# Half of a depthwise convolution as products of diagonal matrices on TensorE, ahead of the products of the modulation panels

**Trace summary.** One profiled execution on the slowest core, in us unless ns is written; L12 is line 12 of the kernel. 1 busy time (PEld: TensorE's weight loads), 2 busy tenths in 40 slices (PEclk: granted clock), 3 DMA queues, 4 the chain that ended last, 5 costly groups with the idle time before them and its releaser, 6 DMA issues.

```text
span 3118.3 us, 29798 instructions
## 1 busy us (share of the span) xinstructions
PE 2559.1 (82%) x11662; PEld 1376.8 (44%) x11662; DVE 897.6 (29%) x1732; ACT 314.7 (10%) x708; POOL 152.1 (5%) x140
## 2 busy tenths in 40 slices
PE   6977995878777479688878679658987999989999
PEld 3434653222222245333323257435654864446844
DVE  1673434101010354310101023663332210372201
ACT  2122111000000211100000011011001000111000
POOL 0540000000000000000000001100000000000000
PEclk8986586999998676798999989667677999999999
DMA  8397105999998430599999841010002434323432
GB/s 302 108 366 235 48 27 240 411 428 428 428 428 356 165 135 36 209 418 428 427 428 428 359 169 68 8 53 1 1 1 78 162 135 162 117 76 132 162 135 94
DMA packets 142612, 654.33 MB, mean 210 GB/s; under 512 B 8368, under 2 KB 24880, under 8 KB 117808
## 3 DMA queue, kind: packets, MB, share of 16 engines
q1 hardware_dynamic: 130704, 609.96, 49.2%
q0 software_dynamic: 6336, 23.07, 1.9%
q10 hardware_dynamic: 5472, 19.93, 1.6%
HBM read 619.38 MB, written 33.55 MB: 209 GB/s over the span
## 4 chain that ended last, share of the span: by engine, by line
PE 67%; DMA 17%; DVE 9%; issue 4%; ACT 2%; SPq 1%; DVEq 0%; POOL 0%; ACTq 0%; POOLq 0%
PE bank L294 64%; DMA big<-in_ex_down 13%; DMA big<-in_mod_w 2%; PE bank L641 1%; DVE big L297 1%; DMA big<-in_ex_gate 1%; PE bank L1357 1%; DVE big L477 1%; DVE big L743 0%; PE bank L782 0%; DMA big<-results,bigi 0%; DMA big<-h_rows,bigi 0%; SPq L248 0%; ACT big L901 0%; DVE big L2085 0%
## 5 line engine op out<-in xcount | busy, mean ns | idle before, releaser
L294 PE MATMUL bank<-big 128*32 128x512 f32 (+13 forms) x10662 | 2393.5, 540 | 432.0 <-issue 168.2
L294 PEld LDWEIGHTS bank<-big 128*32 128x32 f32 (+5 forms) x10662 | 1241.8, 172 | 1498.9 <-issue 1260.8
L1526 DVE COPY big<-bank 128x512 f32<-128x512 f32 x32 | 22.1, 692 | 556.8 <-PE bank L1378 556.8
L297 DVE SCALAR_TENSOR_TENSOR big<-big 128x512 f32<-128x512 f32 (+5 forms) x141 | 126.0, 949 | 73.8 <-ACTq L279 72.1
L1518 DVE TENSOR_TENSOR big<-big,bank 128x512 f32<-128x512 f32 x32 | 34.7, 1085 | 330.7 <-PE bank L294 330.7
L1580 ACT ACTIVATE big<-bank 128x512 f32<-128x512 f32 x64 | 34.7, 594 | 643.6 <-PE bank L294 643.6
L595 DVE TENSOR_TENSOR big<-big,bank 128x512 f32<-128x512 f32 x16 | 11.0, 687 | 275.4 <-PE bank L294 275.4
L467 PE MATMUL bank<-big 128*128 128x128 f32 x176 | 32.5, 350 | 65.1 <-DVEq L279 64.2
L2262 DVE TENSOR_SCALAR big<-bank 128x256 f32<-128x256 f32 x64 | 27.2, 425 | 164.6 <-PE bank L294 164.6
L467 PEld LDWEIGHTS bank<-big 128*128 128x128 f32 x176 | 27.1, 183 | 68.9 <-DVEq L279 67.1
L1573 ACT ACTIVATE big<-bank 128x512 f32<-128x512 f32 x32 | 19.1, 597 | 372.5 <-PE bank L294 372.5
(11 more groups left out here) (256 smaller groups left out, 1067.1 us busy)
## 6 DMA issues: line engine op xcount, KB each, us to landing
big<-in_ex_gate SPq DMA_DIRECT2D x64, 2048.0 KB, 18.4
big<-in_ex_up SPq DMA_DIRECT2D x64, 2048.0 KB, 19.2
big<-in_ex_down SPq DMA_DIRECT2D x64, 2048.0 KB, 19.4
big<-in_mod_w SPq DMA_DIRECT2D x24, 2048.0 KB, 17.5
big<-in_w_up SPq DMA_DIRECT2D x16, 2048.0 KB, 8.9
big<-in_w_down SPq DMA_DIRECT2D x16, 2048.0 KB, 7.8
results<-big ACTq DMA_DIRECT2D x32, 512.0 KB, 10.2
big<-in_w_in_ar SPq DMA_DIRECT2D x7, 2048.0 KB, 8.0
```

The costliest lines, as they stand in the source:

```text
L294: return pe.matmul(out, lhsT, rhs, start=start, stop=stop, skip_group_check=True)
L297: return dve.scalar_tensor_tensor(out=out, in0=in0, scalar=scalar, in1=in1, op0=op0, op1=op1)
```

**Timings so far.**

- time, median of 3 runs: 3114.89 us (3113.69 to 3115.03)
- the profiled execution: time, span: 3120.09 us, 3118.3 us
- TensorE (PE) busy, share of the span: 2559.1 us, 82%
- VectorE (DVE) busy: 897.6 us, 29%
- ScalarE (ACT) busy: 314.7 us, 10%
- GpSimd (POOL) busy: 152.1 us, 5%
- mean granted TensorE clock: 0.852
- read from HBM: 619.38 MB

**Task.**

```python
D_MODEL, SEQ, CTX_LEN, B_WIDTH, CONV_WIDTH = 1024, 256, 256, 512, 31
...
mod = jax.nn.silu(c) @ mod_w[i] + mod_b[i]          # mod_w: (2, 1024, 6144), one row c
modc = jax.nn.silu(c_ctx) @ mod_w[i] + mod_b[i]
sh1, sc1, g1, sh2, sc2, g2 = jnp.split(mod[:, None, :], 6, axis=-1)
...
def _conv_module(u, conv_w, conv_b, ln_g, ln_b):
    a, gate = jnp.split(u, 2, axis=-1)
    glu = a * jax.nn.sigmoid(gate)
    y = lax.conv_general_dilated(glu, conv_w[:, None, :], window_strides=(1,),
                                 padding=[(CONV_WIDTH // 2, CONV_WIDTH // 2)],
                                 dimension_numbers=('NWC', 'WIO', 'NWC'),
                                 feature_group_count=B_WIDTH) + conv_b
    yf = y.astype(jnp.float32)
    mu = jnp.mean(yf, axis=-1, keepdims=True)
    var = jnp.mean((yf - mu) ** 2, axis=-1, keepdims=True)
    yn = ((yf - mu) * lax.rsqrt(var + EPS) * ln_g.astype(jnp.float32) + ln_b.astype(jnp.float32)).astype(u.dtype)
    return jax.nn.silu(yn)
```

**Modification.** In the convolution stage, all 31 taps of the third channel group and 16 taps of the fourth become products on TensorE: the tap's weights stand on the diagonal of a 128x128 matrix, which ScalarE makes by a scaled copy of the identity (16 buffers), and the shifted rows are the moving operand; the 47 products add up in two banks. VectorE keeps the groups one and two and 15 taps of the fourth, GpSimd has no taps any more. VectorE starts the taps of the first group before the other groups are there. On TensorE the 47 products stand ahead of the 20 modulation panels, and the sums of the norm behind them. The panels' columns go to the eighth bank with semaphores of their own, the slot of a panel is released by the last product of the panel itself, the SILU starts once all four groups are normalised, and its table is loaded ahead of that wait. The attention function gets hooks, which nothing uses, and reads its bank numbers from a dictionary.

```diff
         act_to_sp = signal("act_result_for_sp")
         mod_row_ready = signal("mod_row_in_sbuf")
         cond_cleared = signal("cond_cleared")
+        diagonal_ready = signal("tap_diagonal_in_sbuf")
+        tap_used = signal("tap_product_done")
+        cpad_ready = signal("padded_rows_ready")
         mod_ready = signal("mod_columns_in_sbuf")
+        mod_cols_full = signal("mod_columns_in_psum")
+        mod_cols_taken = signal("mod_columns_taken")
         gates_ready = signal("gates_in_sbuf")
         pool_to_dve = signal("pool_result_for_dve")
         pool_to_pe = signal("pool_result_for_pe")
...
@@ -322,41 +327,64 @@
 
             return [add_panel(krows(d["mod_w"][i], 512 * n, 512 * n + 512), KC, 512) for n in range(n0, n1)]
 
-        def mod_pe(ns, rows):
-
-
-            cols = dve_banks.claim(pe)
-
-            def columns(k):
+        class ModProducts:
+
+
+            def __init__(self, ns, rows, follows=True):
+                self.ns, self.rows, self.done, self.follows = ns, rows, 0, follows
+
+            def columns(self, k, last_one):
                 mod_row_ready.wait(pe)
+                if k == 0 and self.follows:
+                    mod_cols_taken.wait(pe)
                 for j in range(4):
-                    at = 2 * (4 * k + j)
-                    ins = mm(cols[:, at:at + 2], rows[k % 2][:, P * j:P * j + P], const("part_sum"), True, True)
-                return ins
-            for k, n in enumerate(ns):
-                w = open_panel(pe, n)
+                    at = 16 + 2 * (4 * k + j)
+                    ins = mm(psum[7][:, at:at + 2], self.rows[k % 2][:, P * j:P * j + P], const("part_sum"), True, True)
+                if last_one:
+                    ins.then_inc(mod_cols_full.sem, 1)
+
+            def panel(self):
+
+                k = self.done
+                self.done += 1
+                w = open_panel(pe, self.ns[k])
                 b = act_banks.claim(pe)
                 for c in range(KC):
                     g = 32 * (c % 4)
                     ins = mm(b[g:g + 32, :], cond[:, c, :], w[:, c, :], c < 4, c >= 4)
-                full(act_banks, ins)
-                pe_used(n)
+                ins.then_inc(panel_used.sem, 1)
+                panel_used.sent += 1
+                full(act_banks, mm(b[0:2, 0:2], ident[0:32, 64:66], ident[0:32, 64:66], False, True))
                 if k:
-                    columns(k - 1)
-            full(dve_banks, columns(len(ns) - 1))
-
-        def mod_act(ns, rows):
-
-            for k in range(len(ns)):
+                    self.columns(k - 1, False)
+
+            def last_columns(self):
+                self.columns(len(self.ns) - 1, True)
+
+            def all(self):
+                for _ in self.ns:
+                    self.panel()
+                self.last_columns()
+
+            def row(self, k):
+
                 b = act_banks.take(act)
-                A(act.activation(rows[k % 2], b[:, :], ACT.Copy), act_banks.freed)
+                A(act.activation(self.rows[k % 2], b[:, :], ACT.Copy), act_banks.freed)
                 tell(A, mod_row_ready)
 
+        mod_batches = []
+
+        def mod_act(products):
+
+            for k in range(len(products.ns)):
+                products.row(k)
+
         def mod_dve(i, n0, n1):
 
-            b = dve_banks.take(dve)
-            V(dve.tensor_tensor(mod_col[:, i, n0:n1, :], b[:, 0:2 * (n1 - n0)].rearrange("p (n r) -> p n r", r=2),
-                                last(col(f"modb_{i}")[:, n0:n1], 2), ALU.add), dve_banks.freed)
+            mod_cols_full.wait(dve)
+            V(dve.tensor_tensor(mod_col[:, i, n0:n1, :], psum[7][:, 16:16 + 2 * (n1 - n0)].rearrange("p (n r) -> p n r", r=2),
+                                last(col(f"modb_{i}")[:, n0:n1], 2), ALU.add))
+            tell(V, mod_cols_taken)
             for k, at in enumerate((8, 32)):
                 if n0 <= at < n1:
                     V(stt(norm_a[:, i, k], mod_col[:, i, at:at + KC, :], 1.0, last(col(f"ln{k + 1}_{i}"), 2),
...
@@ -402,14 +431,14 @@
                 for k in range(4):
                     norm.square(k)
                     norm.root(k)
-                mod_act(first, rows)
+                mod_act(products)
                 dve_to_act.wait(act)
                 for k in range(4):
                     norm.second_half(k)
 
             def pe_part():
                 act_to_pe.wait(pe)
-                mod_pe(first, rows)
+                products.all()
                 for k in range(4):
                     norm.transposes(k)
                 dve_banks.settled(pe)
...
@@ -802,14 +831,26 @@
             w = d["w_in_ab"][0]
             ps = [add_panel(krows(w, 768 + 512 * k, 1280 + 512 * k), KC, 512) for k in range(2)]
             pq = [add_panel(krows(w, 0, 512), KC, 512), add_panel(krows(w, 512, 768), KC, 256)]
-            mods = [mod_panels(0, 4, 12), mod_panels(1, 0, 12)]
             rows = [view(HT + 2048 + 512 * k, 512) for k in range(2)]
+            mods = [ModProducts(mod_panels(0, 4, 12), rows), ModProducts(mod_panels(1, 0, 12), rows)]
+            mod_batches.extend(mods)
             cw = col("conv_w", HC, TAPS)
             head_ss = small[:, 48:88]
+            PE_TAPS, DIAGONALS = 16, 16
+
+            def diagonal(n):
+                return sq.rearrange("p j t -> p (j t)")[:, P * (n % DIAGONALS):P * (n % DIAGONALS) + P]
 
             def sp_part():
-                for n in ps + pq + mods[0] + mods[1]:
+                for n in ps + pq + mods[0].ns + mods[1].ns:
                     load_panel(n)
+
+            def norm_sums(src):
+                dve_to_pe.wait(pe)
+                b = dve_banks.claim(pe)
+                for j in range(HC):
+                    ins = mm(b[:, :], ones, src[:, j, :], j == 0, j == HC - 1)
+                full(dve_banks, ins)
 
             def pe_part():
                 value, gate = open_panel(pe, ps[0]), open_panel(pe, ps[1])
@@ -823,62 +864,85 @@
                     pe_used(n)
                 rows_of_panel(pq[0], range(4), 512, ht, act_banks)
                 rows_of_panel(pq[1], range(4), 256, ht, act_banks)
-                for ns in mods:
-                    mod_pe(ns, rows)
-                for src in (acc, sq):
-                    dve_to_pe.wait(pe)
+                for j, ks in ((2, range(TAPS)), (3, range(PE_TAPS))):
                     b = dve_banks.claim(pe)
-                    for j in range(HC):
-                        ins = mm(b[:, :], ones, src[:, j, :], j == 0, j == HC - 1)
-                    full(dve_banks, ins)
+                    cpad_ready.wait(pe, 3 if j == 2 else 1)
+                    for k in ks:
+                        diagonal_ready.wait(pe)
+                        mm(b[:, :].rearrange("p (s t) -> p s t", s=2), diagonal(tap_used.sent), cpad[:, j, :, k:k + SEQ],
+                           k == 0, k == ks[-1]).then_inc(tap_used.sem, 1)
+                        tap_used.sent += 1
+                    full(dve_banks, mm(b[0:2, 0:2], ident[0:32, 64:66], ident[0:32, 64:66], False, True))
+                for products in mods:
+                    products.all()
+                norm_sums(acc)
+                norm_sums(sq)
                 mod_ready.wait(pe)
                 gates_pe(0, range(4), act_banks)
 
+            def glu(j):
+                act_to_dve.wait(dve)
+                b = dve_banks.take(dve)
+                V(dve.tensor_tensor(cpad[:, j, :, pad:pad + SEQ], b[:, :].rearrange("p (s t) -> p s t", s=2),
+                                    e[:, j % 2].rearrange("p (s t) -> p s t", s=2), ALU.mult), dve_banks.freed)
+                tell(V, dve_to_act)
+                tell(V, cpad_ready)
+
+            def tap(j, k, first):
+                src = cpad[:, j, :, k:k + SEQ]
+                o = acc[:, j, :].rearrange("p (s t) -> p s t", s=2)
+                if first:
+                    V(dve.tensor_scalar(o, src, cw[:, j, k:k + 1], col("conv_b")[:, j:j + 1], ALU.mult, ALU.add))
+                else:
+                    V(stt(o, src, cw[:, j, k:k + 1], o))
+
             def dve_part():
                 V(dve.memset(cpad, 0.0))
-                for j in range(HC):
-                    act_to_dve.wait(dve)
-                    b = dve_banks.take(dve)
-                    V(dve.tensor_tensor(cpad[:, j, :, pad:pad + SEQ], b[:, :].rearrange("p (s t) -> p s t", s=2),
-                                        e[:, j % 2].rearrange("p (s t) -> p s t", s=2), ALU.mult), dve_banks.freed)
-                    tell(V, dve_to_act)
-
-                tell(V, dve_to_pool)
-                done = {}
+                glu(0)
+                for j in range(1, HC):
+                    for k in range(10 * j - 10, 10 * j):
+                        tap(0, k, k == 0)
+                    glu(j)
+                tap(0, TAPS - 1, False)
                 for k in range(TAPS):
-                    for j in range(HC - 1 if k < POOL_TAPS else HC):
-                        src = cpad[:, j, :, k:k + SEQ]
```

(91 more changed lines are left out.)

**Outcome.** The edit cost 0.67% of the run time.

| | before | after |
|---|---|---|
| time, median (20 runs each) | 3114.94 us (3102.35 to 3119.29) | 3129.51 us (3119.20 to 3157.23) |
| ratio, 95% interval | | 1.0067 (1.0049 to 1.0085) |
| the profiled execution: time, span | 3120.09, 3118.3 us | 3122.98, 3121.1 us |
| PE busy | 2559.1 us | 2556.4 us |
| DVE busy | 897.6 us | 847.1 us |

The change makes the kernel 0.67% slower, about 15 us, where 48 us were forecast. The runs of after lie in two groups, 16 from 3119 to 3136 us and 4 from 3151 to 3157 us. The profiled one is of the first group, so the two traces differ by 2.8 us only and have to be read by stage.

What follows compares the result with a forecast made beforehand. The modulation panels' DMA was taken to set the convolution stage's pace. Panel products 48.7 us later, 1.7 us less for the norm's sums and 2 us more for the SILU made plus 49 us: 3163 us, range 3151 to 3178.

Steps and rivals of the forecast that it cites:

- the main mechanism: Convolution stage: 47 products before the first panel product leave all six ring slots full, DMA still until about 209 us.
- What limits the stage: Convolution stage: modulation panels' DMA, 5.43 us a panel, sets the pace; work taken from VectorE and GpSimd is worth nothing by itself.
- What the products cost: TensorE before the panels: 40.4 us plus about 3 us at half speed; last panel products end 48.7 us later, at 292.4 us.
- What lies behind the stage: Stages after the convolution: they start from its gates, so nothing there takes back the plus 49 us.
- the SILU's wait for all four multiplications: End of the norm: SILU waits for four multiplications instead of one, 2 us more.
- The rival it named: Norm's sums and attention: dense products keep TensorE at full clock; over 49 us saved gives 3105 us; faster by over 0.2%: 0.05.

**Why the prediction was wrong.**

The kernel became 14.6 us slower (3114.94 to 3129.51 us, ratio 1.0067, 1.0049 to 1.0085); the prediction was 3163 us, 48 us slower, with a range from 3151 to 3178 us (its terms add up to 49 us on 3114.89 us, which would be 3164 us). The direction was right, and so was the main mechanism, products that stop the DMA of the weight panels. The total was not, because two effects act against each other and the prediction had only the first:

- **47 products ahead of the panels: about 45 to 48 us slower.** With the rest of the change in place and only the new end of the norm put back to the old one, the kernel took 3159.64 us against 3111.20 us of before, 48 us more (ratio 1.0154, 1.0133 to 1.0174). With the rest in place and the products given back to VectorE it took 3078.90 us against 3124.14 us of the change on the same chip, 45 us less.
- **The new end of the norm: about 28 to 35 us faster,** by the clock of the attention behind it. The new end is that the four SILUs wait together for the last of four multiplications, and that VectorE does not wait for the table load behind them. Put alone into the kernel before it gave 3083.19 us against 3111.20 us, 28 us less (0.9937, 0.9907 to 0.9967). Taking it out of the changed kernel cost 35 us between medians (3159.64 against 3124.14 us, measured in two sets of runs; against the 3129.51 us above it is 30 us).

**What limits the stage: right.** The prediction held that the DMA of the modulation panels sets the pace and that taking taps from VectorE and GpSimd is worth nothing by itself. With all 124 taps on VectorE, and none on GpSimd or TensorE, the first gate product, which ends the stage, came at 267.41 us, 4.9 us before that of the kernel before; so the taps do not set the end of the stage.

**What the products cost: right in kind, 4 to 9 us too much.** The prediction was that they hold all six slots of the ring and so stop the DMA. The trace shows a DMA share of 0.00 from 153 to 200 us. The products themselves were sized at 43.4 us, 40.4 us and 3 us for a half clock at their start, and took 42.6 us. The prediction put the last panel products at 292.4 us and the stage 49 us late; VectorE had them at 287.67 us, and the first gate product was 39.8 us late. Of the difference 3.4 us are an earlier start: TensorE began the projections at 46.07 us instead of 50.01 us, since the transposes ahead of them ran at full clock in this trace (3.69 us instead of 6.30 us), and so began the products at 159.6 us where 163 us was assumed. The first sum of the norm, 6.76 us at half clock before, took 3.4 us. Both are properties of the execution as much as of the change: in a second trace of the same changed kernel the products began at 161.9 us and the first gate product was 44.9 us late. With TensorE kept idle for the same time instead of busy, the DMA stood still as well and the first gate product came at 317.14 us: what counts is that nothing consumes the panels. With three products behind each panel instead of 47 ahead of all, it came at 286.61 us, 25.5 us earlier than with the change, and TensorE, busy in all 62 us of a stretch, was then the limit.

**What lies behind the stage: wrong, and this step broke the forecast.** The prediction booked the SILU's wait for all four multiplications as a cost of 2 us and put at nothing what the stages behind give back, since they start from the gates. The cost was right: the pause of TensorE ahead of the first gate product grew by 1.6 us, from 6.62 to 8.26 us. But in the trace of the changed kernel the granted clock came back to 1.00, the 2.4 GHz level, at the break between the two halves of the attention, about 62 us behind the first gate product. In the kernel before it stayed at 0.50, 1.2 GHz, to the end of the attention. From the first gate product to the load behind the attention that took 135.4 us instead of 162.2 us, 26.8 us given back. In the medians the new end of the norm was worth 28 us in the kernel before and 35 us in the changed one. It shifts the odds and does not settle each run: over the eight traces the clock returned at the break and stayed in four of the six with the new end, and in neither of the two with the old one. In the other two with the new end it rose there for about 3 and 7 us only.

**The rival it named: right in place, wrong in cause.** It said that the dense products might keep TensorE at full clock into the attention. The attention is where the time came back. But nothing was kept at full clock: the first half of the attention ran at 0.52 in the changed kernel as in the one before, and the clock rose at the break. And with no products at all the clock came back in the same way (181 records in 36 us, clock 1.00), and with all 47 and the old end it did not (112 records, clock 0.50). The products are not the cause.

The Trainium skill, page "TensorE: Matmul & The Clock Gate", Part 1, says that half rate is the default and that "activity releases the throttle", and calls the moment at which it is released dependent on the phase of a free-running monitor. The second part fits these runs in kind: the unchanged program, run again, had the second half of the attention at 0.55 instead of 1.00 and took 158.5 us for what had taken 135.4. The first does not describe them: TensorE was busy in 48.81 of 49 us at 0.52 in the first half of the attention of the kernel before, and in 32.58 of 36 us at 1.00 in the second half of the changed one. The measurement decides here. A busy share alone does not tell which level a stage of small, dependent products gets.

**What stays open.** That the end of the norm moves the time is shown in both directions; how it does so is open. The length of the pause does not settle it, as two executions of the same changed kernel had the same 8.26 us and one kept the low clock. The common wait of the SILUs and the wait of VectorE that fell away are not separated. The profiled executions of the kernels with the old end differ by less than their medians (3150.7 against 3118.3 us of span, 32 us, where the medians have 48 us); 40.6 us of delay and 2.6 us more in the attention stand against 10.8 us less in later stages. That is the trace of the kernel before more than the change: at 3120.09 us it is slower than all of its 20 timed runs, and the kernel before with only the new end, the same program in those stages, took 13.2 us less there in its trace. Why that execution was slower there is open. And the delayed kernel with an idle TensorE had runs in both groups in equal parts, so the products may still shift the odds.

**What to carry to other kernels.**

Work that is independent of a ring of weight buffers must not stand ahead of its consumer on the same engine: once the ring is full the DMA stops for as long as that work lasts, and a stream that the DMA limits pays for it: here 40 to 45 us for 42.6 us of products. Work taken off an engine that is already waiting brings nothing, whatever its busy time says. And when a total moves by less than one stage's difference between full and half clock, compare the granted clock of the stages behind the edit, in more than one execution, before the edit is credited: here the only gain of the change lay in a detail that had been booked as a cost.

**What the runs showed of the hardware that was not expected.**

- An attention of small fp32 products has two paces. At a granted clock of 0.50 TensorE looks full (34.70 of 36 us) and does 112 records; at 1.00 it is busy in 32.58 us and does 182, with VectorE at 28.31 instead of 17.78 us. Each holds for tens of microseconds without a change in the program.
- The odds of the pace can be moved by an edit on other engines. What four SILUs on ScalarE wait for, and whether VectorE waits for a table load behind them, was worth 28 us in a kernel of 3111 us, and 8 of the 12 runs with the edit lay at 3075 to 3086 us, 4 at 3105 to 3117 us.
- A tap by VectorE has no fixed price. The timeline of VectorE shows it, first before, then after:

```profile
...
110.67 54.14 DVE L297 SCALAR_TENSOR_TENSOR big<-big 128x512 f32<-128x512 f32 x48
...
```

```profile
...
139.67 1.54 DVE L302 SCALAR_TENSOR_TENSOR big<-big 128x512 f32<-128x512 f32 x2
...
```

While GpSimd worked on its taps, a tap took VectorE 1.13 us (54.14 us for 48); with GpSimd idle it took 0.77 us (1.54 us for 2). The two kernels take the taps in another order, but the order is not it: with all taps on VectorE, one list of taps took about 0.74 us each from 112 to 161 us (46.79 us for 63), GpSimd idle, and about 1.2 us each from 163 to 193 us (29.18 us for 24), while GpSimd turned queries and keys. So taking the taps off GpSimd made VectorE's own a third cheaper. Why the one engine slows the other is not shown by these runs.
